# One layer of a hybrid decoder: value tiles between key, query and attention units, attention beside the mLSTM, splits three units ahead, first weights in quarters

## The chip, the cores and the metric

The kernel runs on the 8 NeuronCores of one Trainium2 chip, as one launch of one program; each core takes its own 64 positions of the prompt and one of the 8 sample rows. The time is device microseconds of the slowest core. Nothing is sent between the cores.

## What is computed

```python
h = rmsnorm(x, norm1); z = h @ w_in          # au av | bq bk bv | cq ck cv co | ci cf
a = gelu(au) * (tril(w_s) @ rmsnorm(gelu(av)) + b_s)                # 4 groups x 128
b = sink_attn(rmsnorm(bq), band(rmsnorm(bk)), band(bv), rel_bias)   # 16 heads, window 128
c = rmsnorm(mlstm(cq, ck, cv, ci, cf)) * sigmoid(co)                # 4 heads
x = x + concat(a, b, c) @ w_out
f = (silu(conv(h2 @ w_up)[:, :FF]) * conv(h2 @ w_up)[:, FF:]) @ w_down   # h2 = rmsnorm(x, norm2)
x = x + f
```

D is 2048, FF 5632, the prompt has 512 positions, each of 8 sample rows one. The caches and states of the attention, the mLSTM and the convolution are outputs too. All is float32.

## The kernel before

**Units.** Every core reads all weights, 178 units of 128 x 2048 floats (1,024 KB each): 30 of w_in (`IN_UNITS`), 16 of w_out (unit 30 is the first; `U_OUT`), and 132 of the FFN from unit 46 (`U_FFN`), four of w_up and two of w_down in each of 22 groups. SyncE issues the loads in the order of the units; a load waits until a place of the ring is free (`half_used`, which TensorE counts up by one at the end of each half unit).

**Splits.** A float32 product is made of three products in the fp32r format. For each half unit ScalarE writes `w_hi` (`hi`, line 863) and VectorE the rest, `low` (`lo`, line 1157), which takes the place of the raw weights. TensorE multiplies by w_hi the two parts of the activations, and by low the upper part. w_hi has six slots of a half unit; ScalarE and VectorE split unit u+2 in the turn of their loops in which TensorE works on unit u.

**Kinds of unit.** The keys and values of the mLSTM need many positions: `ck` (2 units) and `cv` (4) are wide tiles (`is_wide`), with 516 tokens. `bk`, `bv` and the four `av` are tiles of the last 198 tokens, `cq` (2) of 70. The rows `bq` (8), `au` (4), `co` (4) and all later units are row units: 70 tokens stand still and the weights pass, 12 matmuls of 512 columns (lines 551 and 555).

**Order.** `IN_UNITS` is the order of the input units, and the tables `PE_STEPS`, `PE_MID` (middle of a unit), `ACT_STEPS`, `DVE_STEPS` and `DVE_MID` say behind which unit each engine does which step of the work between the products. Before, it is: two ck, then cv and cq, then bq, bk, bv, av, au, co. Steps of the mLSTM: `values` turn cv, `keys` turn ck, `c_scores` the products of ck and cq, `c_sums` those with the values, `c_sample` the sample's, `c_norm` the norm of its output. Steps of the attention, in two groups of four head pairs each: `group` turns the bq rows, `scores`, (exponentials on ScalarE), `prob` scales, `turn` transposes, `out` multiplies by the values. `s_*` are the sample row's. Last come the norm of av (`v_turn`, `v_square`, `v_scale`, `v_mix`), and `mix_b`, `mix_a`, `mix_c`, which split the three results into mix_hi and mix_lo for the output product.

Before, the output units begin with the attention's quarters (1 and 2, whose tokens are mix 4 to 12) and end with the mLSTM's (3).

**Buffers.** The ring has 5 places at first, 4 more once cv 3 is done (over h_early), 3 after the tiles (over h_side) and 1 when the output units begin: 13. `free_after`, `place_of` and `load_after` plan them.

```python
    def used_before(k):
        return max(k - SPLITS + 1, 0)
```

Of the kernel before, what the change touches and what calls it, by code (L numbers as in the profile page):

```python
# [28 lines left out]
P = 128  # L29
# [29 lines left out]
IN_UNITS = [("ck", 0), ("ck", 1), ("cv", 0), ("cv", 1), ("cq", 0), ("cv", 2), ("cq", 1), ("cv", 3), ("bq", 0), ("bq", 1), ("bq", 2),  # L59
            ("bq", 3), ("bk", 0), ("bq", 4), ("bq", 5), ("bq", 6), ("bq", 7), ("bv", 0)] + \  # L60
           [(kind, i) for kind in ("av", "au", "co") for i in range(4)]
U_BK, U_BV, U_AV, U_AU, U_CO, U_OUT = 12, 17, 18, 22, 26, 30

TILE_BANK = {("ck", 0): 0, ("ck", 1): 2, ("cv", 0): 4, ("cv", 1): 0, ("cq", 0): 2, ("cv", 2): 4, ("cq", 1): 3, ("cv", 3): 0,
             ("bk", 0): 2, ("bv", 0): 0, ("av", 0): 2, ("av", 1): 0, ("av", 2): 2, ("av", 3): 0}
GROUP_BANK = (3, 1, 3, 1)
OUT_BANK = (0, 3, 2, 1)
# [40 lines left out]
ROWS, ROWS_N = packed([("sel", 4 * P), ("sel_pair", 2 * P), ("bias_i", 1), ("bias_f", 1), ("m_state", 1),  # L108
# [3 lines left out]
def hybrid_layer(nc, io):  # L112
# [63 lines left out]
    av = r_z.take("av", [P, 4, NS])  # L176
    au = r_z.take("au", [P, 4, NT])
# [111 lines left out]
    sel = row("sel").rearrange("p (a n) -> p a n", a=4)  # L289
# [10 lines left out]
    def done(n):  # L300
# [4 lines left out]
                                                              (ring_o, low_o, 1)) for i in range(n)]  # L305
    EARLY_DONE, SIDE_DONE, OWN_DONE = done(IN_UNITS.index(("cv", 3))), half_no(U_AU, 0), half_no(U_OUT, 0)
    unit_in = [s(f"unit_in{i}") for i in range(len(raw_places))]
    first_in_half = [[s(f"first_half{n}{half}") for half in range(2)] for n in range(2)]

    free_after = [0] * RAW + [EARLY_DONE] * RAW_E + [SIDE_DONE] * RAW_H + [OWN_DONE]  # L310
# [7 lines left out]

    def raw(n):
        return raw_places[place_of[n]][0]  # L320

    def landed(n, half):
        if n < 2:
            return first_in_half[n][half], 16
        return unit_in[place_of[n]], 16 * load_no[n]

    def split_at(n, half):

        return w_hi[:, half_no(n, half) % SPLITS, :], raw_places[place_of[n]][1][:, half * HALF:(half + 1) * HALF]
# [62 lines left out]
    def store(eng, dst, src):  # L392
# [6 lines left out]
    PE_MID = {2: ["norm"], 5: ["rows_out"], 7: ["c_scores"]}  # L399
    PE_STEPS = {2: ["gates"], 5: ["keys"], 6: ["values0"], 8: ["values1", "c_outer"], 9: ["c_sums"], 10: ["c_state"],  # L400
                11: ["c_sample"], 13: ["k_norm", "c_norm"], 14: ["group0"], 15: ["scores0"], 18: ["turn0", "v_own"], 19: ["group1"],
                20: ["out0"], 21: ["scores1"], 22: ["s_scores"], 24: ["turn1", "s_turn"], 25: ["out1"], 26: ["s_out"],
                27: ["group2", "v_turn"]}
    ACT_STEPS = {1: ["norm"], 2: ["gates", "gates_log"], 4: ["gates_exp"], 5: ["bias", "decays"], 7: ["values0"], 8: ["values1"],
                 10: ["c_sums"], 11: ["c_state"], 12: ["group0"], 13: ["q_root0", "k_square", "c_square"], 14: ["k_root", "c_root"],
                 16: ["scores0"], 17: ["group1"], 18: ["q_root1"], 19: ["turn0", "v_own"], 22: ["scores1"], 23: ["s_scores"],
                 24: ["v_gelu"], 25: ["turn1"], 26: ["group2"], 28: ["v_square", "u_gelu"], 29: ["group3"]}
# [9 lines left out]

    def after(table, n, name, g):
        table.setdefault(n, []).append((name, g))

    for g in range(NC4):
        n = U_OUT + 3 * NC4 + g
        after(DVE_AFTER, n + 1, "add_mixed", g)
# [58 lines left out]
    def _(pe):  # L482
# [300 lines left out]
        for i, (g, q) in enumerate(OUT_ORDER):  # L783
# [13 lines left out]
            if i == 1:  # L797
                step("v_mix")
# [961 lines left out]
```

## Time and profile before

| what | value |
|---|---|
| median of 3 runs | 692.15 us (691.35 to 692.88) |
| the profiled execution | 691.91 us |
| its span on the slowest core (6) | 690.1 us; the other cores 684.4 to 687.7 |
| TensorE, VectorE, ScalarE busy | 629.9, 563.6, 481.7 us |
| mean granted clock of TensorE, core 6 | 0.968 of 2.4 GHz |
| moved by DMA | 196.12 MB, mean 284 GB/s |

The times in a view are counted from the start of the span. "Busy" of TensorE is modelled, with ends that overlap the next start; so starts are compared with starts.

### The profile page before, as it was taken

To read this page: it belongs to the slowest core of one execution; us is meant where nothing else is said; L and a number is where in the kernel's file an instruction comes from. 1 tells how busy PE (TensorE), PEld (TensorE's weight loads), DVE (VectorE), ACT (ScalarE), POOL (GpSimd) and SP (SyncE) were. 2 spreads that over 40 slices of the span, in tenths; PEclk is the share of its full clock that TensorE was granted. 3 is DMA by queue.
4 is the path that set the end of the run, shared out by engine and by line. 5 is a ranking of instruction groups with operands and counts; after the bars stand their busy time and mean duration, and the time that the engine had idled before them with its cause. 6 is when DMAs were issued, how large, how long until landed. Compare 5 with 4: busy or idle time off the path is not lost.

```text
span 690.1 us, 11011 instructions; the slowest of 8 cores (684.4 to 690.1 us)
## 1 busy us (share of the span) xinstructions
PE 629.9 (91%) x3151; PEld 428.5 (62%) x3151; DVE 563.6 (82%) x823; ACT 481.7 (70%) x693; POOL 25.3 (4%) x54
## 2 busy tenths in 40 slices
PE   3999999968984879988999999999999999989996
PEld 3898998846952546644666666666666666545553
DVE  3787865586867469788999999999999998888886
ACT  3943134446545758778888888888888887777883
POOL 0000001000000000000000000000100000000010
PEclk9999999989896989999999999999999999999999
DMA  8961354996376869999999999999999999999992
GB/s 213 350 219 62 123 170 134 303 292 236 135 233 221 284 218 281 341 317 349 328 333 348 345 342 338 327 349 345 341 340 319 350 348 346 341 317 350 350 343 86
DMA packets 28823, 196.12 MB, mean 284 GB/s; under 512 B 3762, under 2 KB 4282, under 8 KB 5590
## 3 DMA queue, kind: packets, MB, share of 16 engines
q1 hardware_dynamic: 26868, 191.81, 82.2%
q10 hardware_dynamic: 1898, 3.62, 1.8%
q8 instruction: 28, 0.46, 0.3%
q14 instruction: 29, 0.24, 0.2%
HBM read 194.14 MB, written 1.27 MB: 283 GB/s over the span
## 4 chain that ended last, share of the span: by engine, by line
PE 68%; DVE 10%; DMA 7%; ACT 5%; issue 4%; SPq 4%; DVEq 0%; POOL 0%; ACTq 0%; POOLq 0%
PE ps L551 36%; PE ps L555 18%; DMA ring<-units 5%; SPq L453 4%; PE ps L527 3%; DVE low_ring L1157 2%; DMA x<-x 2%; PE ps L535 2%; ACT w_hi L863 2%; PE ps L523 2%; ACT sx L991 1%; PE ps L533 1%; PE ps L825 1%; PE ps L700 1%; DVE sx L1397 1%
## 5 line engine op out<-in xcount | busy, mean ns | idle before, releaser
L1157 DVE TENSOR_TENSOR low_ring<-ring,w_hi 128x1024 fp32r<-128x1024 f32 x156 | 184.0, 1220 | 30.8 <-ACT w_hi L863 30.3
L863 ACT ACTIVATE w_hi<-ring 128x1024 fp32r<-128x1024 f32 x156 | 157.4, 1050 | 43.6 <-PE ps L535 19.1
L1157 DVE TENSOR_TENSOR low_ring_e<-ring_e,w_hi 128x1024 fp32r<-128x1024 f32 x106 | 124.3, 1220 | 20.9 <-ACT w_hi L863 20.9
L551 PE MATMUL ps<-w_hi,h_hi 128*70 128x512 f32 x352 | 139.1, 395 | 2.3 <-ACT w_hi L863 2.3
L551 PE MATMUL ps<-w_hi,h_lo 128*70 128x512 f32 x352 | 138.8, 394 | 0.0
L863 ACT ACTIVATE w_hi<-ring_e 128x1024 fp32r<-128x1024 f32 x106 | 106.5, 1052 | 18.9 <-PE ps L535 8.7
L1157 DVE TENSOR_TENSOR low_ring_h<-ring_h,w_hi 128x1024 fp32r<-128x1024 f32 x72 | 84.7, 1219 | 12.3 <-ACT w_hi L863 12.3
L863 ACT ACTIVATE w_hi<-ring_h 128x1024 fp32r<-128x1024 f32 x72 | 72.0, 1051 | 3.8 <-DMA ring_h<-units 2.7
L551 PE MATMUL ps<-w_hi,gate_hi 128*70 128x512 f32 x176 | 70.3, 400 | 4.2 <-DVE gate_lo L1530 2.2
L551 PEld LDWEIGHTS ps<-w_hi,h_hi 128*70 128x70 f32 x352 | 49.2, 140 | 35.3 <-issue 3.7
L551 PE MATMUL ps<-w_hi,gate_lo 128*70 128x512 f32 x176 | 69.5, 395 | 0.0
L551 PEld LDWEIGHTS ps<-w_hi,h_lo 128*70 128x70 f32 x352 | 49.3, 140 | 31.8 <-issue 0.4
L527 PE MATMUL ps<-h_side,w_hi 128*128 128x396 f32 (+1 forms) x192 | 48.1, 347 | 0.0
L555 PE MATMUL ps<-low_ring,h_hi 128*70 128x512 f32 x136 | 42.4, 393 | 1.3 <-DVE low_ring L1157 1.3
L1518 DVE SCALAR_TENSOR_TENSOR conv<-zp,param,conv 128x68 f32<-128x68 f32 x176 | 39.0, 283 | 2.3
L555 PE MATMUL ps<-low_ring_e,h_hi 128*70 128x512 f32 x116 | 36.9, 399 | 0.8 <-DVE low_ring_e L1157 0.7
L551 PEld LDWEIGHTS ps<-w_hi,gate_hi 128*70 128x70 f32 x176 | 24.9, 141 | 19.5 <-issue 5.7
L1139 POOL COPY zp<-param 128x8 f32<-128x8 f32 x22 | 15.7, 714 | 532.3 <-ACT zp L1078 532.3
L527 PEld LDWEIGHTS ps<-h_side,w_hi 128*128 128x128 f32 x192 | 34.5, 199 | 0.2
L551 PE MATMUL ps<-w_hi,mix_hi 128*70 128x512 f32 x64 | 26.1, 408 | 8.3 <-DVE mix_lo L1461 8.3
L551 PEld LDWEIGHTS ps<-w_hi,gate_lo 128*70 128x70 f32 x176 | 24.8, 141 | 14.3 <-issue 0.4
L535 PE MATMUL ps<-h_side,low_ring 128*128 128x198 f32 (+1 forms) x192 | 33.4, 271 | 0.0
(307 smaller groups left out, 964.1 us busy)
## 6 DMA issues: line engine op xcount, KB each, us to landing
ring<-units SPq DMA_DIRECT2D x76, 1024.0 KB, 14.1
ring_e<-units SPq DMA_DIRECT2D x53, 1024.0 KB, 15.7
ring_h<-units SPq DMA_DIRECT2D x36, 1024.0 KB, 17.2
ring_o<-units SPq DMA_DIRECT2D x11, 1024.0 KB, 18.1
x<-x SPq DMA_DIRECT2D x3, 1032.0 KB, 17.8
ring<-units SPq DMA_DIRECT2D x4, 512.0 KB, 14.8
param<-param ACTq DMA_DIRECT2D x1, 1187.0 KB, 7.5
x<-x SPq DMA_DIRECT2D x2, 516.0 KB, 6.5
```

The lines of the kernel that those rows point to most:

```text
L453: sp.dma_start(raw(u), io["units"][u]).then_inc(unit_in[place_of[u]], 16)
L523: pe.matmul(ps[:, bank(u), 0:S0], w, h_early[:, k, part, :], start=(k == 0 and part == 0), stop=False, skip_group_check=True)
L527: pe.matmul(side_out(u)[:, 0:2 * (XW - a)], w, h_side[:, k, :, a - S0:NS], start=(k == 0), stop=False, skip_group_check=True)
L533: pe.matmul(ps[:, bank(u), 0:S0], w, h_early[:, k, 0, :], start=False, stop=(k == KC - 1), skip_group_check=True)
L535: mm = pe.matmul(side_out(u)[:, 0:XW - a], w, h_side[:, k, 0, a - S0:NS], start=False, stop=(k == KC - 1), skip_group_check=True)
L551: pe.matmul(to, tokens(k, part), upper[:, i * COLS:(i + 1) * COLS], start=(start and part == 0), stop=False, skip_group_check=True)
L555: mm = pe.matmul(to, tokens(k, 0), lower[:, i * COLS:(i + 1) * COLS], start=False, stop=stop, skip_group_check=True)
L700: pe.matmul(ps[0:QN, 4 + a, 0:2 * NK], bq[:, 4 * i + a, 0:QN], kz[:, :, 0:NK], start=True, stop=True)\
L863: nc.scalar.activation(split_at(n, half)[0], raw(n)[:, half * HALF:(half + 1) * HALF], ACT.Copy).then_inc(s("w_hi"), 1)
L1139: nc.gpsimd.tensor_copy(z[:, :, :, QN:QN + 2], conv_state[:, GJ * g:GJ * g + GJ, :, :].rearrange("p b i w -> p i b w"))\
L1157: tt(lower, raw(n)[:, half * HALF:(half + 1) * HALF], upper.bitcast(F32), SUB).then_inc(s("w_lo"), 1)
L1518: o = stt(out=c, in0=zp[:, g % 2, i, b, w:w + ND], scalar=taps[:, GJ * g + b, i, w:w + 1], in1=c, op0=MULT, op1=ADD)
```

## The change

It touches four things.

1. The order of the input units. The wide value tiles stand between others: ck, ck, cv 0, bk, two bq, cv 1, two bq, cq, cv 2, cq, bv, four bq, cv 3, then av, co, au. The step tables follow: the attention's first group runs before the mLSTM's values, which need room of their own now (`v_tok`, one place of the ring in the early region; sx holds one group instead of two).
2. The output units begin with quarter 3 (the mLSTM's) of all four column groups, then 1 and 2, and end with 0.
3. From unit 18 on, splits are made three units ahead, with two more slots of w_hi. The ring gets 5, then 2, 3, 1 and 1 places: 12.
4. Units 0 and 1 are loaded and split in parts of a quarter, a quarter and a half. Two matmuls over copies with an own row each replace eight that spread the rows of the gates.

```diff
-IN_UNITS = [("ck", 0), ("ck", 1), ("cv", 0), ("cv", 1), ("cq", 0), ("cv", 2), ("cq", 1), ("cv", 3), ("bq", 0), ("bq", 1), ("bq", 2),
+IN_UNITS = [("ck", 0), ("ck", 1), ("cv", 0), ("bk", 0), ("bq", 0), ("bq", 1), ("cv", 1), ("bq", 2), ("bq", 3), ("cq", 0),
...
-OUT_ORDER = [(g, q) for g in range(4) for q in (1, 2)] + [(g, 0) for g in range(4)] + [(g, 3) for g in range(4)]
+OUT_ORDER = [(g, 3) for g in range(4)] + [(g, q) for g in range(4) for q in (1, 2)] + [(g, 0) for g in range(4)]
...
-RAW, RAW_E, RAW_H = 5, 4, 3
-SPLITS = 6
+RAW, RAW_E, RAW_H = 5, 2, 3
+SPLITS, SPLITS_E = 6, 2
+U_AHEAD = 18
...
-    free_after = [0] * RAW + [EARLY_DONE] * RAW_E + [SIDE_DONE] * RAW_H + [OWN_DONE]
+    free_after = [0] * RAW + [EARLY_DONE] * RAW_E + [SIDE_DONE] * RAW_H + [VALUES_DONE, OWN_DONE]
...
+    free_after = [0] * SPLITS + [EARLY_DONE] * SPLITS_E
+    hi_place, hi_after = [], []
+    for k in range(2 * UNITS):
+        i = min(range(len(hi_places)), key=lambda place: (free_after[place], place))
+        hi_place.append(i)
+        hi_after.append(free_after[i])
+        free_after[i] = k + 1
...
         load_x(0)
-        load_half(0, 0)
+        load_part(0, 0, COLS)
         load_x(1)
-        load_half(1, 0)
+        load_part(1, 0, COLS)
         load_x(2)
+        load_part(0, COLS, HALF)
+        load_part(1, COLS, HALF)
         load_x(3)
-        load_half(0, 1)
-        load_half(1, 1)
+        load_part(0, HALF, UNIT)
+        load_part(1, HALF, UNIT)
...
-            pe.wait_ge(s("mix_lo"), (2, 1, 1, 3)[q])
+            pe.wait_ge(s("mix_lo"), (3, 2, 2, 1)[q])
...
-        for u in range(U_OUT):
-            if u:
+        for u in range(1, U_OUT):
+            if u < U_AHEAD:
                 hi(u + 2)
+            if u >= U_AHEAD - 1:
+                hi(u + 3)
             for name in ACT_STEPS.get(u, ()):
                 step(name)
```

ScalarE around the softmax of the first attention group, before (w_hi is a pair of splits of one unit, sx the exponentials, q_sq and z_bq the reading of a bq group, p_t the copies of the turned probabilities, q_ms the root for the second group):

```order
L863 ACTIVATE w_hi<-ring 128x1024 x4
L991 ACTIVATE sx,sm<-sx,neg 66x194 x8
L993 ACTIVATE es<-es 66x8
L863 ACTIVATE w_hi<-ring 128x1024 x2
L910 ACTIVATE q_sq<-ps,rs_tok 70x512
L912 ACTIVATE z_bq<-ps,rs_tok 70x512
L863 ACTIVATE w_hi<-ring 128x1024 x2
L985 ACTIVATE q_ms<-q_ms,scale 70x8
L863 ACTIVATE w_hi<-ring 128x1024 x2
L1006 ACTIVATE p_t<-ps 128x132
```

and now:

```order
L896 ACTIVATE w_hi<-ring 128x1024 x4
L1036 ACTIVATE sx,sm<-sx,neg 66x194 x8
L1038 ACTIVATE es<-es 66x8
L896 ACTIVATE w_hi<-ring 128x1024 x4
L955 ACTIVATE q_sq<-ps,rs_tok 70x512
L957 ACTIVATE z_bq<-ps,rs_tok 70x512
L1051 ACTIVATE p_t<-ps 128x132
L1052 ACTIVATE p_t<-ps 66x132
L1051 ACTIVATE p_t<-ps 128x132
L1052 ACTIVATE p_t<-ps 66x132
L1030 ACTIVATE q_ms<-q_ms,scale 70x8
```

The splits of two units (19 and 20) now stand between the exponentials and the reading of the second group, and p_t is copied right behind that. By `hi_after`, the second half of unit 20 waits for half_used 36, the end of cv 3 (unit 17).

TensorE between the sample's scores (param) and the turn of the second group (sx), before; h_own are row units, two pairs of lines each:

```order
L705 MATMUL ps<-param,bq 8x256
L551 MATMUL ps<-w_hi,h_own 70x512 x4
L555 MATMUL ps<-low_ring_e,h_own 70x512 x2
L551 MATMUL ps<-w_hi,h_own 70x512 x4
L555 MATMUL ps<-low_ring_e,h_own 70x512 x2
L551 MATMUL ps<-w_hi,h_own 70x512 x4
L555 MATMUL ps<-low_ring_e,h_own 70x512 x2
L551 MATMUL ps<-w_hi,h_own 70x512 x4
L555 MATMUL ps<-low_ring_e,h_own 70x512 x2
L713 MATMUL ps<-first,sx 128x66
```

and now, with co 2 and co 3 as the row units (nq belongs to the mLSTM's sample, ch_sq to the norm of its output):

```order
L701 MATMUL ps<-nq,first 128x4
L732 MATMUL ps<-param,bq 8x256
L573 MATMUL ps<-w_hi,h_own 70x512 x4
L577 MATMUL ps<-low_ring_e,h_own 70x512 x2
L573 MATMUL ps<-w_hi,h_own 70x512 x4
L577 MATMUL ps<-low_ring_e,h_own 70x512 x2
L573 MATMUL ps<-w_hi_e,h_own 70x512 x4
L577 MATMUL ps<-low_ring,h_own 70x512 x2
L573 MATMUL ps<-w_hi_e,h_own 70x512 x4
L577 MATMUL ps<-low_ring,h_own 70x512 x2
L715 MATMUL ps<-ch_sq,first 128x280
L742 MATMUL ps<-first,sx 128x66
```

The mLSTM's sample step and the norm of its output, which stood far ahead of this place before, now lie around these two units, and the norm stands in front of the turn.

## Rows read from the trace of the kernel before

**Rows 1.** Busy time by stretch, core 6: stretch, length, engines, granted clock, DMA share, GB/s.

```profile
41.66:144.00 102.34, 96.84 (x695) 86.71 (x693) 70.28 (x125) 34.98 (x44) 3.83 (x6) 0.98 0.52 168
144.00:192.00 48.00, 43.77 (x238) 37.25 (x238) 37.91 (x63) 27.80 (x53) 0.00 (x0) 0.86 0.59 210
192.00:251.30 59.30, 38.21 (x171) 23.57 (x170) 36.28 (x56) 33.30 (x67) 0.00 (x0) 0.83 0.70 244
...
340.00:500.00 160.00, 160.00 (x725) 97.50 (x724) 150.58 (x207) 136.61 (x189) 8.86 (x20) 1.00 1.00 340
...
674.00:690.00 16.00, 10.20 (x36) 5.67 (x36) 10.21 (x14) 6.22 (x8) 0.00 (x0) 0.89 0.20 66
```

**Rows 2.** The chain in order of time, output units: start, length, what.

```profile
280.52 0.93 PE ps L551 x4
...
283.30 0.93 PE ps L551 x4
```

**Rows 3.** SyncE's issues in order of time: start, length, how many.

```profile
251.34 0.33 SPq L453 DMA_DIRECT2D ring<-units  x1
...
643.69 3.47 SPq L453 DMA_DIRECT2D ring_e<-units  x1
```

**Rows 4.** The list of TensorE's waits: us in total, times, longest.

```profile
PE ps L551 <- DVE mix_lo L1461: 8.3, 1, 8.3
PE ps L713 <- DVE s L1410: 7.2, 1, 7.2
PE ps L681 <- ACT kv_rs L962: 5.2, 1, 5.2
```

**Rows 5.** Timeline of the first 40 us: start, length, instruction, idle before.

```profile
17.77 0.56 ACT L880 ACTIVATE h_early<-x,scale 128x318 fp32r<-128x318 f32 x1 [2.01 <-DMA x<-x]
...
34.77 0.53 PE L495 MATMUL ps<-h_early,w_hi 128*128 128x318 f32 x2 [1.36 <-DVE h_side L1175]
```

**Rows 6.** Timeline of TensorE: half of cv 0, a narrow tile, the scores behind it.

```profile
41.66 0.48 PE L523 MATMUL ps<-h_early,w_hi 128*128 128x318 f32 x2
...
47.53 1.05 PE L590 MATMUL ps<-sq,first 128*128 128x258 f32 x4
...
187.72 1.79 PE L527 MATMUL ps<-h_side,w_hi 128*128 128x396 f32 x8
...
192.55 2.77 PE L700 MATMUL ps<-kz,bq 128*66 128x388 f32 x8
194.86 1.38 PE L551 MATMUL ps<-w_hi,h_own 128*70 128x512 f32 x4
```

**Rows 7.** Timelines of VectorE and ScalarE, the mLSTM's sample and the first softmax.

```profile
138.46 0.16 DVE L1151 COPY num<-ps 128x4 f32<-128x4 f32 x1
...
142.29 0.68 DVE L1270 TENSOR_REDUCE q_ms<-q_sq 70x8 f32<-70x512 f32 x1
...
157.22 1.96 DVE L1397 SCALAR_TENSOR_TENSOR sx<-ps,bias 66x388 f32<-66x388 f32 x4
...
161.75 1.28 ACT L991 ACT_TABLE_LOAD   x1 [5.77 <-DVE neg L1257]
163.04 0.46 ACT L991 ACTIVATE sx<-sx,neg 66x194 f32<-66x194 f32 x1
...
166.68 1.99 ACT L863 ACTIVATE w_hi<-ring 128x1024 fp32r<-128x1024 f32 x2
...
167.82 2.36 DVE L1157 TENSOR_TENSOR low_ring<-ring,w_hi 128x1024 fp32r<-128x1024 f32 x2 [6.16 <-ACT w_hi L863]
...
170.67 1.77 DVE L1262 TENSOR_TENSOR sx<-sx,sm 66x1552 f32<-66x1552 f32 x1
```

**Rows 8.** The page's DMA issues: count, KB each, median us from issue to landing.

```profile
ring<-units SPq DMA_DIRECT2D x76, 1024.0 KB, 14.1
...
ring<-units SPq DMA_DIRECT2D x4, 512.0 KB, 14.8
```

**Rows 9.** Timeline of TensorE near the end of the span.

```profile
675.73 0.42 PE L551 MATMUL ps<-w_hi,gate_hi 128*70 128x512 f32 x1 [1.98 <-ACT w_hi L863]
```

More of the change, by code:

```diff
@@ L394, in store @@
         eng.dma_start(dst, src).then_inc(s("stored"), 16)
[L399 to L407, printed above, removed]
@@ L408, in hybrid_layer @@
-    DVE_MID = {3: ["gate_rows"], 5: ["rows_out", "decay"], 7: ["c_scores"], 16: ["scores0"], 17: ["prob0"], 19: ["turn0"],
-               22: ["scores1"]}
-    DVE_STEPS = {2: ["gates"], 4: ["g_scale"], 5: ["keys"], 7: ["v_diag"], 8: ["c_outer"], 12: ["c_sample", "q_sum0"],
-                 13: ["q_scale0"], 14: ["k_norm", "group0"], 17: ["q_sum1"], 18: ["q_scale1"], 19: ["group1"],
-                 20: ["c_norm", "out0"], 23: ["prob1", "s_scores"], 24: ["s_prob"], 25: ["turn1", "s_turn"], 26: ["out1"],
-                 27: ["s_out", "a_wm"], 29: ["v_scale"]}
@@ L415, in hybrid_layer @@
-    AFTER = 12
+    PE_MID = {2: ["norm"], 17: ["turn0"]}
+    PE_STEPS = {2: ["gates"], 3: ["rs_turn"], 6: ["k_norm"], 8: ["rows_out"], 10: ["keys", "group0"], 12: ["c_scores"], 13: ["v_own"],
+                14: ["scores0"], 17: ["out0"], 18: ["values0", "group1"], 19: ["values1", "c_outer"], 20: ["c_sums"],
+                21: ["scores1"], 23: ["c_state", "c_sample", "s_scores"], 25: ["c_norm", "turn1"], 26: ["group2", "s_turn", "out1"],
+                27: ["s_out", "v_turn"]}
+    ACT_STEPS = {1: ["norm"], 2: ["gates"], 3: ["gates_log"], 5: ["k_square"], 7: ["gates_exp"], 8: ["k_root"], 9: ["group0"],
+                 10: ["q_root0", "bias", "decays"], 14: ["v_own"], 16: ["scores0"], 17: ["group1", "turn0", "q_root1"],
+                 19: ["values0"], 20: ["values1"], 21: ["c_sums"], 23: ["scores1"], 24: ["c_state"], 25: ["c_square"],
+                 26: ["turn1", "s_scores", "c_root", "group2"], 27: ["co_sig", "v_gelu"], 28: ["v_square0"],
+                 29: ["v_square1", "mix_c", "mix_b"]}
@@ new lines, in hybrid_layer @@
+    DVE_MID = {6: ["gate_rows"], 10: ["decay"], 17: ["prob0", "turn0"]}
+    DVE_STEPS = {2: ["gates"], 4: ["rs_tok"], 7: ["g_scale"], 8: ["k_norm"], 9: ["rows_out", "q_sum0"], 10: ["q_scale0"],
+                 11: ["keys", "group0"], 13: ["c_scores"], 15: ["scores0"], 17: ["q_sum1", "q_scale1", "ones", "out0", "v_diag"],
+                 19: ["group1"], 20: ["c_outer"], 22: ["scores1"], 24: ["prob1", "c_sample"], 25: ["s_scores"],
+                 26: ["turn1", "s_prob"], 27: ["s_turn", "out1", "c_norm"], 28: ["s_out", "mix_c", "a_wm"],
+                 29: ["v_scale", "split_c", "split_b"]}
@@ L416, in hybrid_layer @@
+    AFTER = 13
     ACT_AFTER, DVE_AFTER = {}, {}
@@ L488, in first_tiles @@
                     upper, lower = split_at(u, half)
-                    pe.wait_ge(s("w_hi"), half_no(u, half) + 1)
+                    part = 2 * min(q, 2) + u + 1
+                    pe.wait_ge(s("first_hi"), part)
                     for k in range(4 * q, 4 * q + 4):
@@ L1457, in step @@
                 tt(mix[:, 0:4, :], mix[:, 0:4, :], au[:], MULT).then_inc(s("mix_a"), 1)
-        def split_mixed(n, tiles):
-            dve.wait_ge(s("mix_hi"), n)
-            tt(mix_lo[:, tiles, :], mix[:, tiles, :], mix_hi[:, tiles, :].bitcast(F32), SUB).then_inc(s("mix_lo"), 1)
-        for u in range(U_OUT):
-            if u:
+        for u in range(1, U_OUT):
+            if u < U_AHEAD:
                 lo(u + 2)
+            if u >= U_AHEAD:
+                lo(u + 3)
             for name in DVE_MID.get(u, ()):
                 step(name)
+            if u == U_AHEAD - 1:
+                lo(u + 3)
             if u == 1:
```

354 lines of the change are left out of this document (206 added, 148 removed).

## The prediction

> **What bounds the kernel now.** The profiled execution took 691.9 us, the median of the runs is 692.15. I make the sum against 691.9 and add 0.2 at the end.
>
> I read the stages first. From 340 to 500 us TensorE is busy all the time and so are the DMA engines, at 340 GB/s [rows 1]. Which of them sets the end? A unit of weights is 1,024 KB (1.049 MB): 3.08 us at 340 GB/s. TensorE needs 2.78 us for it (two units start at 280.52 and 283.30) [rows 2]. TensorE is the faster one and eats the lead of the ring; the loads set the end. Loads finish at about 674 (the share of DMA falls to 0.20 in the stretch that starts there) [rows 1], TensorE 12 us later. The load of unit 43 is issued at 251.34, as soon as output unit 30 is done, and no place was free before it; the last one, unit 177, at the end of the row of 643.69 [rows 3]. So 135 units take 674 - 251.3 = 422.7 us, 3.13 each. Hence the rule of this forecast: **end = (time at which unit 30 is done) + (units not yet asked for) x 3.13 + about 16 us of tail.** Whatever brings unit 30 forward moves the end; whatever TensorE gains behind it does not.
>
> What holds unit 30 back is TensorE. Between 41.66 and 251.3 it is idle for 5.5 + 4.2 + 21.1 = 30.8 us (stretch less busy time) [rows 1]; the list of waits names most: 8.3 for mix_lo at the first output unit, 7.2 at the second attention turn, 5.2 at the norm of the keys [rows 4]. DMA was at 0.52 to 0.70 meanwhile [rows 1], so loads would follow. The granted clock in these stretches (0.98, 0.86, 0.83) means that the lower level, 1.2 GHz, held for 2 x (0.02 x 102 + 0.14 x 48 + 0.17 x 59) = 38 us; I take some 21 of them to lie in the waits and 17 in work at half rate, 8.5 us lost, 1.7 for each of five waits (those three, the first turn and the sample's turn).
>
> **The change, part by part.**
>
> *First weights by quarters.* Last time ScalarE waited 2.01 us for an x piece at 17.77, and TensorE 1.36 us at 34.77 for the last columns of h [rows 5]. Now 0.5 MB less lies ahead of the third x piece (1.5 us), and the first squares (1.9 us of ScalarE) fill the hole instead of following it. Walked through, the last h piece is complete at 33 instead of 37 us, and TensorE, then continuously busy from 12.2, ends the two tiles at 37.7 instead of 41.66: **-3.9**. Bounds: 0 (the small transfers gain nothing) and -4.5.
>
> *The rows' spreading* (eight small matmuls become two, one transpose goes elsewhere): 3.0 us to 1.8, **-1.2**.
>
> *The new order.* Prices: wide tile 11.8 (half of one is 41.66 to 47.53), narrow tile 4.8 (187.72 to 192.55), row unit 2.8, scores 2.3 [rows 2, 6]; splits of a unit 2.0 on ScalarE and 2.3 on VectorE, score reading 4.5 (157.22 to the table load at 161.75), exponentials 4.9 with the load of 1.28 (161.75 to 166.68), probabilities 2.3 (1.77 and small steps), c_sample 3.8 (138.46 to 142.29) [rows 7]. Work is unchanged, so only waits count. I followed the three queues unit by unit; where TensorE still waits:
> - Gates 0.9 as before; q_scaled behind the reading of cv2, 1.7; v_own behind the score products of the mLSTM, 1.1.
> - turn0 in the middle of cv3. From the start of scores0 TensorE has 2.3 + 2.8 + 2.8 + 5.9 = 13.8 us of work. The chain: VectorE ends a split 2.2, reads 4.5, ScalarE's exponentials 3.7 (no load, Exp was used last), its split of unit 19 2.0, VectorE's half split 1.2, probabilities 2.3 = 15.9. Wait 2.2.
> - out0 behind cv3. ScalarE splits unit 20 **before** it copies the first group and p_t, and the second half has to wait for a w_hi slot that cv3 itself frees. Half a split 1.0, group1 1.3, p_t 0.8: wait 3.1, new.
> - c_norm behind co 3. From scores1: VectorE's tile reading and split 3.5, scores 4.5, exponentials with a load 4.9, split 2.0, half split 1.2, probabilities 2.3, c_sample 3.8, square 0.4 = 22.8, against TensorE's 2.3 + 4 x 2.8 + 3.0 of steps = 16.5: wait 6.3. turn1 behind it needs VectorE's first step on the sample's scores, which stands behind another split: 1.8.
> - First output unit: from the end of au 2, half a split, the second squares, root with a load, mix_hi, v_scale, mix_lo = 6.7 against one unit: wait 3.9 instead of 8.3.
>
> Together 21.0 instead of 30.8: **-9.8**. Four of them exceed 2 us, so the clock costs 4 x 1.7 instead of 5 x 1.7: **-1.7**. What is late next is the mLSTM's norm.
>
> *Places.* The ring has twelve places where it had thirteen, so at the end of unit 30 only unit 42 can be asked for: one more unit behind it, **+3.1**. The five places in the input units cost nothing while a load has four units of time: the shortest such interval is 14.6 us (asked at the end of bv, needed for cv3), longer than the page's median to landing in a saturated queue, 14.1 [rows 8].
>
> *Splits three ahead.* They remove waits of 2.3 us behind the output units, but those lie behind unit 30 and under the loads: 0. At the end TensorE waited 1.98 us for a split that ScalarE made only after the gate's arithmetic [rows 9]; now that split stands ahead of it: **-1.0** (0 to -2).
>
> *Hops.* My chains have no time between instructions on different engines; a half split of ScalarE ends at about 167.68 (half of the pair at 166.68) and VectorE starts on it at 167.82 [rows 7], 0.15 us later, and some thirteen such hops lie on the path: **+2.0**.
>
> Sum: -3.9 - 1.2 - 9.8 - 1.7 + 3.1 - 1.0 + 2.0 = **-12.5**. 691.9 - 12.5 = 679.4, with 0.2 for the median **679.6**.
>
> A switch of ScalarE's function table is 1.28 us in the row (161.75), and the exponential starts 0.01 us behind it [rows 7]. The Trainium skill (ScalarE: Activation LUTs, What ACT_TABLE_LOAD costs) puts a switch at about 2.66 us, 1.38 of drain included. By that figure the two switches on TensorE's waits (Exp before c_norm, root before mix_lo) would make the time 2.8 us longer, 682.4; the row decides for 1.28.
>
> **Rivals.**
>
> *A: forecast*, the loads set the end and about ten us of waiting go. Time 675 to 684. Chance 0.55.
>
> *B: more of the waits stay.* For it speaks that the biggest wait I find (8.1 us at c_norm and turn1) is of the old kind, a softmax in light units, and that my clock term is an estimate. If each of the four longer waits is 2 us longer, 679.6 + 8 = 687.6; range 684 to 690.5. Chance 0.14.
>
> *F: the quarters come late.* The start depends on small pieces: the x pieces of 516 KB and the halves of 512 KB now compete with quarters of 256 KB, and if each quarter takes as long to land as a half did, ScalarE waits as before and the start gives nothing: 679.6 + 3.9 = 683.5 (680 to 686). For it: the halves took 14.8 us in the median from issue to landing, as long as whole units [rows 8]; against it: that was time in a queue, and the bytes ahead are fewer. Chance 0.08. The Trainium skill (DMA: Bandwidth & Descriptors, its rule on batching) speaks for it: it wants at least 1 MiB in a DMA for 75% of the peak.
>
> *C: TensorE sets the end.* Then the lost place costs nothing: 679.6 - 3.1 = 676.5, and with all of the tail and no hops 673. Against it: 3.08 us for a load and 2.78 for its matmuls [rows 1, 2]. Chance 0.08 (670 to 677).
>
> *D: slower.* The splits three ahead stand in front of the steps in both queues. I found this once (out0). If each of the four waits has a further pair of splits in its chain that I put beside it, each grows by 2.0 + 2.3 us: 4 x 4.3 = 17.2, 679.6 + 17.2 = 696.8. It decides from three of them on (12.9). For it: ScalarE's second half split can always be held by TensorE's current unit. Against: the orders I walked have it in only one place. Chance 0.08.
>
> *E: no change*, within 0.2% (1.4 us, about what a measurement of this kernel tells from nothing): 690.8 to 693.5, where B and D meet. Chance 0.04. The remaining 0.03 lies below 670.
>
> **Range.** 671 to 689 leaves out D, E, the upper edge of B and the lowest 0.03: a little under 0.2. Faster by over 0.2%: A, B, C, F and the rest, 0.88; within: 0.04; slower 0.08.
>
> **What the new profile would show.** Two first tiles done at about 38; the wait for mix_lo about 4 us; a new wait of about 3 us at the first out product, before av 0; the longest wait, 6 us, on ch_sq or the turn behind it; unit 30 done at about 235 to 238; DMA full from there to about 661; 15 fewer us of idle or slow TensorE before unit 30. Wrong would be: DMA share under 0.95 between 300 and 600 (then C), waits of TensorE for w_hi or low_ring in the row units (then the places or D), or the first tiles still ending at 41.

## The result: 0.8% slower, and what the new profile shows

The changed kernel took 697.99 us in the median of 4 runs (697.25 to 699.0), the one before 692.51 (691.35 to 693.29): ratio 1.0081, 95% interval 1.006 to 1.0103. The forecast was 679.6. The profiled execution took 697.25 us, its span is 695.7 us. First the cores: span and mean granted clock.

```profile
core 4: 692.8 us, clock 0.960
core 5: 686.9 us, clock 0.964
core 6: 695.7 us, clock 0.921
core 7: 693.8 us, clock 0.930
```

Before, all eight cores had 0.968 to 0.973. Now two of them stand at 0.92 and 0.93 and set the time. Busy time by stretch on core 6, in the columns of [rows 1], with PE, PEld, DVE, ACT and POOL:

```profile
37.20:144.00 106.80, 103.14 (x626) 89.08 (x625) 81.16 (x135) 48.24 (x71) 1.75 (x5) 0.90 0.50 181
144.00:192.00 48.00, 41.71 (x253) 39.68 (x252) 26.40 (x48) 17.48 (x25) 2.06 (x1) 0.86 0.38 135
192.00:245.69 53.69, 42.84 (x212) 26.99 (x211) 42.85 (x68) 36.43 (x74) 0.00 (x0) 0.88 0.93 289
...
340.00:500.00 160.00, 160.00 (x682) 97.76 (x681) 140.95 (x196) 129.41 (x179) 5.30 (x18) 0.91 0.99 334
...
674.00:690.00 16.00, 14.18 (x65) 8.52 (x64) 12.43 (x21) 9.66 (x16) 0.73 (x2) 1.00 0.39 141
```

TensorE is idle for 3.7 + 6.3 + 10.9 = 20.8 us up to unit 30, where it was 30.8 [rows 1]. But its clock over the first stretch is 0.90 instead of 0.98. The first tiles were done at 37.05 (41.66 before), the start of cv 0:

```profile
36.97 0.25 PE L525 MATMUL ps<-h_side,low_ring 128*128 128x198 f32 x1
37.05 0.48 PE L546 MATMUL ps<-h_early,w_hi 128*128 128x318 f32 x2
```

The list of TensorE's waits (total, times, longest) has the waits of the forecast, one by one, against those of [rows 4]:

```profile
PE ps L715 <- ACT ch_sq L1002: 6.3, 1, 6.3
...
PE ps L573 <- DVE mix_lo L1331: 3.6, 1, 3.6
PE ps L752 <- ACT p_t L1052: 3.3, 1, 3.3
PE ps L742 <- DVE sx L1327: 3.0, 1, 3.0
PE ps L604 <- DVE z_bq L1352: 2.0, 1, 2.0
...
PE ps L742 <- DVE s L1493: 0.9, 1, 0.9
PE ps L624 <- ACT gate_part L963: 0.9, 1, 0.9
PE ps L710 <- DVE decay L1434: 0.5, 1, 0.5
```

Their sum is 20.5 us; the forecast had 21.0. And yet unit 30 was done at 245.69, where SyncE asks for unit 42, and not at 235 to 238. SyncE's issues (start, length, how many):

```profile
245.69 3.56 SPq L474 DMA_DIRECT2D ring_h<-units  x2
...
653.98 0.33 SPq L474 DMA_DIRECT2D ring_e<-units  x1
```

Where did the time go? Into the clock. Five stretches of core 6 chosen by it (columns as above):

```profile
85.60:95.80 10.20, 10.20 (x44) 10.20 (x45) 6.58 (x18) 3.27 (x5) 0.00 (x0) 0.50 0.47 168
109.50:119.70 10.20, 10.20 (x45) 10.20 (x45) 4.99 (x13) 2.11 (x2) 0.00 (x0) 0.50 0.32 127
253.60:324.50 70.90, 69.08 (x291) 43.53 (x290) 56.30 (x73) 50.67 (x65) 0.42 (x2) 0.81 0.96 315
327.90:414.00 86.10, 86.10 (x344) 52.84 (x343) 70.57 (x103) 66.66 (x92) 1.97 (x10) 0.81 0.94 316
420.00:500.00 80.00, 80.00 (x363) 48.78 (x362) 74.17 (x105) 68.48 (x97) 3.73 (x10) 1.00 0.99 341
```

Two different things are to be seen. In the first two TensorE works without a pause at the lower level, 1.2 GHz: it is the tile cq 0 and the start of cv 2, and cq 1 and bv. In the kernel before, 13.6 of the 35.4 us at the lower level ahead of unit 30 lay in idle time (means over the cores); now it is 3.4 of 41.7. The next two are at a level that no row of before shows, 0.81, from just after unit 30 to 414 us. In the chain (start, length) a unit takes 3.15 us there, and 2.75 at full clock:

```profile
282.85 1.05 PE ps L573 x4
...
286.00 1.05 PE ps L573 x4
...
424.97 0.92 PE ps L573 x4
...
427.72 0.92 PE ps L573 x4
```

3.15 is more than the 3.08 of a load [rows 1], and the loads ran at 315 instead of 341 GB/s, so on this core TensorE sets the pace while the level lasts. Cores 6 and 7 have it together from 254 on, cores 2 and 3 from 647 on, 0, 1, 4 and 5 not at all.

What stood in front of the first low stretch? TensorE's timeline from 83 us, core 6: the small products for the gates' rows (83.70 to 85.50), and the 16 positions of cq 0, a tile of 70 tokens, in matmuls of 140 and 70 columns:

```profile
83.70 0.38 PE L635 MATMUL ps<-first,gates 4*128 4x4 f32 x4 [0.27 <-ACT kv_rs L1010]
83.94 0.58 PE L637 MATMUL ps<-g_s,rows 4*128 4x2 f32 x4
84.39 0.95 PE L639 MATMUL ps<-row_copies,first 4*128 4x280 f32 x3
...
85.50 1.96 PE L550 MATMUL ps<-h_side,w_hi 128*128 128x140 f32 x8
87.26 1.85 PE L558 MATMUL ps<-h_side,low_ring 128*128 128x70 f32 x8
88.92 1.96 PE L550 MATMUL ps<-h_side,w_hi 128*128 128x140 f32 x8
...
105.67 1.04 PE L661 MATMUL ps<-first,ck 128*128 128x128 f32 x8
108.69 0.44 PE L604 MATMUL ps<-first,z_bq 70*128 70x70 f32 x4 [1.98 <-DVE z_bq L1352]
```

In front of the second: transposes of ck, 1.98 us of waiting for the query group, its four transposes, and cq 1.

A narrow tile beside small products did not always do this. In the kernel before, cq 1 stood between the transposes of ck and those of cv, with cv 2 right in front of them and no wait, and took 3.57 us at full clock on all eight cores. On core 6:

```profile
93.10 1.10 PE L527 MATMUL ps<-h_side,w_hi 128*128 128x140 f32 x8
```

**A measure for the rest.** For each core I take, from the records, when unit 30 was done (the issue of the load that waited for it), TensorE's idle time before that, and its *slow work*: busy time times (1 - granted clock), added up. Means over the eight cores, in us; "last stretch" is from unit 30 to the end of the span. Chips are numbered in the order of the experiments; the first is that of the result above.

| kernel, chip | unit 30 | idle | slow work | last stretch |
|---|---|---|---|---|
| before, first | 248.0 | 43.1 | 10.9 | 438.4 |
| changed, first | 244.2 | 32.1 | 19.2 | 446.9 |
| changed, third | 243.4 | 31.9 | 18.8 | 444.7 |
| changed, fifth | 243.0 | 32.6 | 17.8 | 444.5 |

From before (first chip) to changed (third): idle -11.2, slow work +7.9, work at full clock -1.3, together -4.6 at unit 30; the last stretch +6.3. That is the whole result: +1.7 without the level of 0.81.

### The profile page after: what moved, and what is told of

It is laid out like the page before. It is cut to its first block, busy times and chain, and to the rows that moved or that the text cites. A ratio compares the mean times of both kernels' runs of the same rounds, so it can differ in the third digit from the quotient of the medians.

```text
span 695.7 us, 11007 instructions; the slowest of 8 cores (686.9 to 695.7 us)
## 1 busy us (share of the span) xinstructions
PE 653.1 (94%) x3139; PEld 448.9 (65%) x3139; DVE 564.7 (81%) x827; ACT 484.3 (70%) x696; POOL 21.7 (3%) x54
## 4 chain that ended last, share of the span: by engine, by line
PE 79%; DMA 7%; DVE 5%; ACT 4%; issue 3%; SPq 1%; DVEq 0%; ACTq 0%
PE ps L573 39%; PE ps L577 19%; PE ps L550 5%; DMA ring<-units 4%; PE ps L558 3%; DMA x<-x 3%; PE ps L546 3%; DVE low_ring L1214 1%; ACT w_hi L896 1%; PE ps L556 1%; ACT sx L1036 1%; PE ps L858 1%; PE ps L727 1%; DVE sx L1480 1%; PE ps L619 1%
## 5 line engine op out<-in xcount | busy, mean ns | idle before, releaser
L573 PE MATMUL ps<-w_hi,h_hi 128*70 128x512 f32 x264 | 107.0, 405 | 0.0
L573 PE MATMUL ps<-w_hi,h_lo 128*70 128x512 f32 x264 | 106.7, 404 | 0.0
L573 PE MATMUL ps<-w_hi,gate_hi 128*70 128x512 f32 x132 | 54.5, 413 | 3.9 <-DVE gate_lo L1606 3.9
L1214 DVE TENSOR_TENSOR low_ring_e<-ring_e,w_hi 128x1024 fp32r<-128x1024 f32 x28 | 33.1, 1221 | 10.8 <-ACT w_hi L896 10.8
L1214 DVE TENSOR_TENSOR low_ring_e<-ring_e,w_hi_e 128x1024 fp32r<-128x1024 f32 x26 | 30.7, 1221 | 7.2 <-ACT w_hi_e L896 7.2
L896 ACT ACTIVATE w_hi<-ring_e 128x1024 fp32r<-128x1024 f32 x28 | 28.4, 1057 | 11.4 <-PE ps L558 6.0
L573 PE MATMUL ps<-w_hi_e,h_hi 128*70 128x512 f32 x88 | 35.6, 405 | 0.0
L573 PE MATMUL ps<-w_hi_e,h_lo 128*70 128x512 f32 x88 | 35.6, 404 | 0.0
L1214 DVE TENSOR_TENSOR low_ring<-ring,w_hi_e 128x1024 fp32r<-128x1024 f32 x28 | 33.1, 1220 | 0.4 <-ACT w_hi_e L896 0.2
L558 PEld LDWEIGHTS ps<-h_side,low_ring 128*128 128x128 f32 x192 | 33.3, 223 | 0.0
## 6 DMA issues: line engine op xcount, KB each, us to landing
ring_e<-units SPq DMA_DIRECT2D x27, 1024.0 KB, 12.3
```

The costliest lines, as they stand in the source:

```text
L558: mm = pe.matmul(side_out(u)[:, 0:XW - a], w, h_side[:, k, 0, a - S0:NS], start=False, stop=(k == KC - 1), skip_group_check=True)
L573: pe.matmul(to, tokens(k, part), upper[:, i * COLS:(i + 1) * COLS], start=(start and part == 0), stop=False, skip_group_check=True)
L896: nc.scalar.activation(split_at(n, half)[0], raw(n)[:, half * HALF:(half + 1) * HALF], ACT.Copy).then_inc(s("w_hi"), 1)
L1214: tt(lower, raw(n)[:, half * HALF:(half + 1) * HALF], upper.bitcast(F32), SUB).then_inc(s("w_lo"), 1)
```

## Experiments

The theories: **C** (clock), the new order puts small products beside the tiles of cq, and the clock falls on work; **T** and **P** (tail and place), splits three ahead and the lost place lengthen the last stretch; **L** (limit), the level of 0.81 made the slowest core slow. Rivals: **W**, the clock falls for waits alone; **R**, three ahead is needed; **O**, the new order costs by itself.

**Second chip: four variants of the changed kernel.** Splits two ahead:

```diff
-SPLITS, SPLITS_E = 6, 2
-U_AHEAD = 18
+SPLITS, SPLITS_E = 6, 0
+U_AHEAD = 100
...
-        n = U_FFN + unit_of("up", g, 3) + (1 if 0 < g < NG - 1 else 0) + 1
+        n = U_FFN + unit_of("up", g, 3) + (1 if 0 < g < NG - 1 else 0)
```

> The changed kernel with splits two units ahead everywhere, six slots of w_hi as before, and still twelve places. Three theories, against 698.0 for the changed kernel and 692.5 for the one before. T (the tail): in the changed kernel the last unit is done 11.4 us after the last load lands (core 0), before it was 8.1, since the last gate's lower part stands behind a split of one unit more; with two ahead the tail is about 3 us shorter on every core, the stretch from unit 30 to the end 442 instead of 445, and the time about 695. L (the limit): what costs most on the slowest core is the granted clock of 0.81 that a pair of cores shows for about 160 us; if the splits three ahead bring it (TensorE's row units closer together), no core shows it here and the slowest core comes to 689 to 691. R (rival): three ahead helped the row units, and without it TensorE waits for w_hi behind unit 30: 699 to 702.

With the thirteenth place (`RAW_E` 3):

> As the run with splits two ahead, with the unit that the two slots of w_hi took given back to the ring: thirteen places. P (a place is one load in front of the end, as the forecast had it): 3.1 us less than with twelve places from unit 30 to the last landing (426 instead of 429 to 431, as in the kernel before), and 3 us off the time. Rival (the places cost nothing, the extra time from unit 30 to the last landing is lower clock): no difference between the two within 1 us.

The gates' rows in the middle of cv 2:

```diff
-    PE_MID = {2: ["norm"], 17: ["turn0"]}
+    PE_MID = {2: ["norm"], 10: ["rows_out"], 17: ["turn0"]}
...
-    DVE_MID = {6: ["gate_rows"], 10: ["decay"], 17: ["prob0", "turn0"]}
+    DVE_MID = {6: ["gate_rows"], 10: ["rows_out", "decay"], 17: ["prob0", "turn0"]}
```

> The changed kernel with the small products of the gates' rows (rows_out) put back into the middle of cv 2, away from the tile cq 0 that followed them. C (clock): waits before unit 30 fell by 13 us as forecast, but TensorE works 10 us more at reduced clock, because steps of small products stand directly beside the 70-token tiles of cq, whose matmuls are short; apart from each other they did not make the clock fall in the kernel before. Then the lower clock from about 86 to 96 us goes or shrinks to one short stretch, unit 30 is done 3 to 5 us earlier (core 6: 241 to 243 instead of 245.6), the time 694 to 696. Rival W: the clock falls for the waits alone, wherever the small products stand: unit 30 unchanged within 1 us, 697 to 699.

More columns in cq:

```diff
+                    if a == M0:
+                        pe.matmul(side_out(u)[:, 2 * NT:2 * NT + 2 * P], w, h_side[:, k, :, 0:P], start=(k == 0), ...
```

> The changed kernel with extra work: beside each matmul of the two cq tiles that uses w_hi, another one of 256 columns with the same weights, whose result nobody reads (it adds nothing to the output). At full clock it costs 16 x 0.11 = 1.8 us per tile. C (clock): the tile of 70 tokens is what the clock falls on; filled, it stays up, and the tile takes 5.3 us instead of 6.8 although it does more work, cv 2 and bv behind them run at full clock, and unit 30 is done 3 to 6 us earlier. W (the clock falls for the waits alone): both tiles take longer by 1.8 us or more, unit 30 is done 3.6 us or more later, 700 to 702.

Measured: 709.7, 709.8, 710.0 and 719.7 us, the kernel before 715.6. On this chip every core of the four variants showed 0.81 for 147 to 295 us in the profiles; the kernel before has no profile here, but mean clocks of 0.89 to 0.94 in 11 of 13 executions. So the level comes without splits three ahead too, which L had held possible as its cause, and with it the expected times failed. The slowest core (3) of the variant with thirteen places, a stretch of its last part (PE, PEld, DVE, ACT, POOL, clock, DMA):

```profile
340.00:500.00 160.00, 160.00 (x660) 97.77 (x659) 138.23 (x194) 127.35 (x177) 4.16 (x18) 0.86 1.00 337
```

TensorE and the loads are both busy in all of it, so this row doesn't tell which sets the end. The end does: on this core the last load lands at 672.1 and the span ends at 707.4, 35 us later, where it is 12 to 16 without the level. From unit 30 to the last landing thirteen places took 430.3 us and twelve 434.2, in the mean, but TensorE was behind the loads and the time was the same. What the profiles also show is the part before unit 30, where the level plays almost no part: unit 30 at 238.7 with two ahead (idle 29.2, slow work 17.1), at 241.8 with the rows moved (slow work 17.2), cq 0 there in 3.5 us at full clock on all eight cores. The filled tile split the cores: on four the clock stayed at 1.00 from 80 to 125 us, on the other four it fell, to 0.68 to 0.91 in the first 20 of these. The same stretches on core 1:

```profile
84.00:96.00 12.00, 11.73 (x86) 10.62 (x85) 9.72 (x20) 6.41 (x9) 0.00 (x0) 1.00 0.65 207
106.00:118.00 12.00, 10.59 (x85) 10.62 (x86) 7.54 (x17) 3.18 (x3) 0.00 (x0) 1.00 0.46 162
```

and the first of them on core 3:

```profile
84.00:96.00 12.00, 11.73 (x69) 11.23 (x69) 6.86 (x13) 5.21 (x7) 0.00 (x0) 0.72 0.49 165
```

Slow work fell to 15.8 in the mean and the extra columns took it back (unit 30 at 245.2). So a tile of few columns is part of the cause, but filling it is no cure. The wait of 1.98 us in front of cq 1 stood on all eight cores, and on six of them the filled cq 1 ran at full clock (5.5 us): that wait alone does not bring the clock down. The added matmuls write into the bank of cq's result, and the kernel's output is then not the reference's; only the time is read.

**Third chip: the changed kernel again, two parts of the change in the kernel before, and a first sum.**

> The changed kernel again, beside the one before on the same chip. L (the limit decides): on the first chip only the changed kernel showed a granted clock of 0.81, and it was 0.8% slower; on the second chip the kernel before showed it too, on all cores, took 715.6, and relatives of the changed kernel 709.7. If the limit falls on both kernels here, TensorE sets the end of both, nothing that the change gains before unit 30 is taken back by the loads, and the changed kernel is 0.4 to 1.0% faster (3 to 7 us); if it falls on the changed one alone, it is slower again by 0.5 to 1%; if on neither, the cores without it on the first chip say: 681 to 692 for the slowest, a change of at most 0.5%. O (rival: the new order itself costs): slower by 0.5 to 1% whatever the clock shows.

Measured 693.68 against 692.44 us, ratio 1.002 (1.0004 to 1.0036). The profile has 0.81 on no core, and the mean clocks of the other nine executions (0.953 and more) leave no room for a long stretch of it. The loss of 0.8% was 0.2% here, less than the 0.5 to 1% of rival O.

Splits two ahead, thirteen places and the rows moved, together:

> The changed kernel with splits two units ahead, thirteen places, and the small products of the gates' rows back in the middle of cv 2. Each was run alone on the second chip: unit 30 done at 238.9 (two ahead), 241.8 (rows moved) in the mean over the cores, against 244.2 on the first chip for the changed kernel. C (clock) and T (tail) add: unit 30 at 236 to 237, TensorE's work at reduced clock before it 15 us or less, 5 to 8 us less time than the changed kernel on this chip. Rival: the clock's periods move to other steps and the sum is no better than two ahead alone: unit 30 at 238 to 240, 3 to 4 us less.

678.94 us, ratio 0.9802 (0.9769 to 0.9834): 14.7 under the changed kernel, more than expected. Unit 30 at 235.2, idle 29.0, slow work 13.5, last stretch 439.2.

In the kernel before, the quarters alone (the hunks on `load_part`, `hi_first` and `lo_first`):

> The kernel before with one part of the change: units 0 and 1 loaded and split in a quarter, a quarter and a half, with the first squares in front of the third h piece. S (the start as forecast): on core 6 the two first tiles were done at 41.8 before and 37.2 after; here too 4 us earlier, and the end 4 us earlier. Rival S0: over all eight cores the change was only from 39.9 to 38.5, since four cores stood at 37 to 38 before as well; so the start gives about 1.4 us in the mean and the time changes by 1 to 2 us. Rival F: small transfers come late, nothing or a loss.

691.81 us, ratio 0.9985 (0.9967 to 1.0003): not to be told from nothing. The first tiles were done at 38.5 in the mean, 39.5 without the quarters (the next run), but unit 30 at 248.9 and 248.7.

In the kernel before, twelve places (`RAW_E` 3 for 4):

> The kernel before with twelve places in the ring instead of thirteen, nothing else. P: where the loads set the end (no limit), one more load stands behind unit 30: from unit 30 to the last landing 429 instead of 426 us, time +3.1 (695.6 against 692.5). L: where the limit is on, TensorE sets the end, a place costs nothing, and the two kernels agree within 1 us, as the runs with twelve and thirteen places did on the second chip (709.7 and 709.8).

696.19 us, ratio 1.0045 (1.003 to 1.006): a place is worth 3.75 us. From unit 30 to the last landing 429.9 us instead of 426.1 (first chip) and 426.7 (the quarters, this chip).

**Fourth chip: one more step, and the three of the second chip without the level.** The best so far, and the scaling of the first query group in the middle of cv 2:

```diff
-    DVE_MID = {6: ["gate_rows"], 10: ["rows_out", "decay"], 17: ["prob0", "turn0"]}
+    DVE_MID = {6: ["gate_rows"], 10: ["q_scale0", "rows_out", "decay"], 17: ["prob0", "turn0"]}
```

> The best kernel so far (splits two ahead, thirteen places, gates' rows in the middle of cv 2; 678.9 on the third chip) with the scaling of the first query group moved from behind VectorE's reading of cv 2 to the middle of that unit. TensorE waits 2.0 us for it in front of cq 1, and the clock then stands at half for about 10 us through cq 1 and bv. C (clock): with the wait gone the small products and cq 1 lie closer together and the 10 us shrink as well: 2 us of wait and 2 to 4 of clock, 674 to 676. W (the wait alone): 2 us, 677. Rival K: without the wait the row of small products and the 70-token tile still bring the clock down, and VectorE's own reading comes later: no gain within 1 us.

> Splits two units ahead in the changed kernel, twelve places, once more, since on the second chip the limit lay over all comparisons. Where no 0.81 shows: the last stretch (unit 30 to the end) 442.3 us as in the kernel before with twelve places, instead of 444.7 with splits three ahead; unit 30 at 239 instead of 243.5. So 693.7 - 2.4 - 4.7 = 686.6, about 0.9% under the kernel before. Rival R (three ahead is needed behind unit 30): not under 691.

> The same with thirteen places, once more. Where no 0.81 shows, the place is worth what it was in the kernel before (696.2 against 692.4): 3.5 to 4 us, so 683. Rival: within 1 us of the run with twelve places, as on the second chip.

> The changed kernel with the small products of the gates' rows in the middle of cv 2, once more. Where no 0.81 shows: unit 30 at 241.5 instead of 243.5, TensorE's work at reduced clock before it 16 to 17 us instead of 18.8, time 691 to 692, 0.2% under the kernel before. Rival W (the clock falls for the waits alone): 693 to 694.

The kernel before took 699.3 us on this chip. Measured, in this order: 676.96 (ratio 0.9694, 0.965 to 0.9739), 688.64 (0.9856, 0.983 to 0.9883), 689.5 (0.9878, 0.9838 to 0.9918), 696.53 (0.9973, 0.9949 to 0.9998). On this chip the loads came at 335 to 337 GB/s between 340 and 640 us, on the third and fifth at 339 to 341, which makes all last stretches here longer. Two ahead gives what T said, and more; R is out. The rows alone: unit 30 at 240.6, idle 33.0, slow work 14.7, where the changed kernel has 243.4, 31.9 and 18.8 on the third chip. No wait went but one of 0.3 us in front of the rows, and the clock recovered: cq 0 took 3.5 us at full clock on all eight cores, which W does not allow. But cq 1 stayed at 5.9 to 6.8 us on six of them. The thirteenth place shortened the last stretch (445.9 to 443.8), but unit 30 came 1.1 later and the time did not move: inconclusive here. The query group's step gave more than its wait: unit 30 at 228.8, slow work 7.4, where the kernel without it had 235.2 and 13.5 on the third chip.

**Fifth chip: the changed kernel, its clock moves alone, and the best, on one chip.** "Clock only" is the changed kernel with the two moves into the middle of cv 2 and nothing else.

> The changed kernel a third time, as the yardstick of this chip. Without any 0.81: 1 to 2 us over the kernel before, as on the third chip (693.7 against 692.4), TensorE's idle time before unit 30 at 32, its work at reduced clock there 18 to 19. If the 0.81 goes with the kernel (theory L1) it shows here in most executions of the changed kernel and in none of the one before; if with the chip (L2), in both or in neither.

> The changed kernel with only the two moves that concern the clock: the small products of the gates' rows in the middle of cv 2, and the scaling of the first query group in the middle of cv 2 too. Splits three ahead and twelve places stay. C: the two periods of low clock at 85 to 120 us go but for a short one, unit 30 at 234 to 236 instead of 243.5, the time 8 us under the changed kernel on this chip, and 1% under the one before. W (the moves save only the wait of 2.0 us): 2 us.

> The changed kernel with splits two ahead, twelve places, on the same chip as the changed kernel itself: unit 30 about 4 us earlier, the last stretch 2.4 shorter, so 6 to 7 us less than the changed kernel. Rival R (three ahead is needed behind unit 30): within 2 us of it.

> Both moves, and splits two ahead with thirteen places. On top of the clock moves alone: the last stretch 439 instead of 444.7 and unit 30 some 4 us earlier (the half split that waited for cv 3 is gone), so 8 to 10 us less, and 2.5 to 3% under the kernel before.

| kernel, fifth chip | median us | ratio to before (95%) | unit 30 | idle | slow work | last stretch |
|---|---|---|---|---|---|---|
| before | 693.7 | | | | | |
| changed | 694.0 | 0.9996 (0.9968 to 1.0024) | 243.0 | 32.6 | 17.8 | 444.5 |
| clock only | 684.0 | 0.9858 (0.9778 to 0.9937) | 234.6 | 30.8 | 11.0 | 444.5 |
| two ahead, 12 places | 686.3 | 0.9884 (0.9822 to 0.9947) | 238.8 | 29.3 | 17.2 | 442.3 |
| both moves, two ahead, 13 places | 671.1 | 0.9666 (0.9607 to 0.9725) | 228.3 | 27.7 | 7.9 | 438.7 |

The two moves are worth 10.0 us (8.4 at unit 30 in the mean of the cores), of which 1.8 are idle time; both tiles of cq took 3.5 to 3.6 us on all eight cores. The expectation gave W 2 us. That is too little, though, if the clock falls for waits, since the second move takes a wait away: for cq 1 this run does not separate the wait from the small products behind it. Splits two ahead are worth 7.7, and R is out again. The last row beats both kernels by 3.3%. In it, on the slowest core (7), cq 0 and cq 1 on TensorE's timeline:

```profile
85.60 1.01 PE L549 MATMUL ps<-h_side,w_hi 128*128 128x140 f32 x8
86.45 1.02 PE L557 MATMUL ps<-h_side,low_ring 128*128 128x70 f32 x8
87.30 1.10 PE L549 MATMUL ps<-h_side,w_hi 128*128 128x140 f32 x8
...
102.89 1.04 PE L660 MATMUL ps<-first,ck 128*128 128x128 f32 x8
...
103.98 1.10 PE L549 MATMUL ps<-h_side,w_hi 128*128 128x140 f32 x8
```

The same eight matmuls take 1.0 us where they took 1.96, and the stretches are at full clock:

```profile
85.00:106.00 21.00, 21.00 (x158) 20.16 (x157) 16.95 (x35) 10.65 (x14) 0.00 (x0) 1.00 0.61 196
106.00:115.00 9.00, 9.00 (x68) 8.73 (x68) 7.66 (x17) 4.24 (x4) 0.00 (x0) 1.00 0.60 220
```

**The end, three ahead and two ahead.** From the last landing to the end of the span the changed kernel takes 15.2 us (third chip) and 16.0 (fifth), the two other variants with three ahead and no 0.81 14.5 and 15.1, the one before 12.3, those with two ahead 11.8 to 12.7. ScalarE and TensorE in the changed kernel on the third chip (core 5; last landing 675.8):

```profile
671.04 2.01 ACT L896 ACTIVATE w_hi<-ring_h 128x1024 fp32r<-128x1024 f32 x2 [0.39 <-DMA ring_h<-units]
...
676.46 0.32 ACT L1152 ACTIVATE conv<-conv 128x136 f32<-128x136 f32 x1 [2.07 <-DVE conv L1594]
676.68 1.99 ACT L896 ACTIVATE w_hi<-ring 128x1024 fp32r<-128x1024 f32 x2
678.58 0.30 ACT L1158 ACTIVATE gate_hi<-gate 128x140 fp32r<-128x140 f32 x1
...
680.66 0.42 PE L573 MATMUL ps<-w_hi,gate_hi 128*70 128x512 f32 x1 [2.33 <-DVE gate_lo L1606]
```

and with two ahead on the fifth (core 2; last landing 671.3):

```profile
669.18 0.32 ACT L1151 ACTIVATE conv<-conv 128x136 f32<-128x136 f32 x1 [2.06 <-DVE conv L1593]
669.40 1.99 ACT L895 ACTIVATE w_hi<-ring_h 128x1024 fp32r<-128x1024 f32 x2
670.59 0.42 PE L572 MATMUL ps<-w_hi,gate_hi 128*70 128x512 f32 x1 [1.80 <-ACT w_hi L895]
671.30 0.30 ACT L1157 ACTIVATE gate_hi<-gate 128x140 fp32r<-128x140 f32 x1
```

Where the loads set the pace, a step behind the split of unit u+3 waits for the landing of unit u+3, one load later than behind u+2. The last gate's silu comes 0.7 us behind the last landing, instead of 2.1 ahead of it, and TensorE waits for the gate.

## Why the prediction was wrong

*Bound and rule: right.* The end was unit 30 plus the units not asked for, wherever the level of 0.81 was absent: 426 to 427 us from unit 30 to the last landing with thirteen places, 428 to 430 with twelve, and 431 to 436 on the fourth chip with its slower loads. The DMA share was 0.98 between 300 and 600 us, so the sign that the forecast named for its C is not there. The rule fails where the level of 0.81 holds, since a unit then takes 3.15 us.

*The start, -3.9: too large.* On core 6 it came as said (4.6). But before, four cores had their first tiles at 37 to 38 already; the mean moved by 1.4, and the run with the quarters alone, 1.0 us earlier at the first tiles, shows nothing at unit 30 or the end. I had taken one core's delay for the kernel's.

*Rows' spreading, -1.2: right.* The small products took 2.9 us on core 6 before (81.90 to 84.82) and take 1.8 now (83.70 to 85.50).

*Waits, -9.8, and hops, +2.0: the waits right, the hops not borne out;* 20.5 instead of 21.0, and each of the four long ones within 0.8. Idle time fell by 11.2 in the mean, 1.1 of it ahead of the first tiles. The other 10.1 stand against 9.8 less 2.0 for the hops, so the hops did not cost what the forecast gave them. Its chain to c_norm adds up to 22.6 and not 22.8, which changes nothing; with 1.28 us for the table load it came out at the 6.3 that was measured.

*Clock, -1.7: this step failed.* It was +6 to +8 us: 17.8 to 19.2 on three chips, where the kernel before had 10.9 and its two relatives on the third chip 11.6 and 12.4. I priced the lower clock by the number of long waits, as if only a wait brought it down and what it costs lay behind that wait. The order was changed from units to units of other widths, and I had followed its waits but not what TensorE does between them. Shown: two moves that leave all the work in place, and take 1.8 us of idle time, take 6.8 us of slow work and 10.0 us of time away. Moving the rows alone, which takes away no more than a wait of 0.3 us, brought cq 0 from 4.1 to 6.9 us (mean 5.4, three chips) to 3.5 on all cores. Not shown: which neighbour of cq weighs how much, as filling the tile gave both outcomes, and for cq 1 what share the wait in front of it has. It is not the wait alone, as the filled cq 1 shows, and small products beside a narrow tile are not enough either, as cq 1 in the kernel before shows.

*Places, +3.1: right in kind,* 3.75 measured in the kernel before, nothing in the time where TensorE sets the end, and not to be seen in the time on the fourth chip.

*Splits three ahead, -1.0 at the end: wrong in sign,* +2 to +4, about 3.0. I looked at which step stands behind which split, and not at which load that split waits for. Before unit 30 they cost too: without them idle time is 3 us less, the wait that I had found at out0.

*Sum.* Forecast -12.5. Measured without the level of 0.81: -4.6 + 6.3 = +1.7 in the mean, +1.2 in the time on the third chip. Of the 14.2 us between, 9.6 are the clock term; 4.2 lie in the last stretch, where the tail alone accounts for 4.0 (+3.0 for -1.0).

*The level of 0.81* did the rest on the first chip: cores 6 and 7 need 450.1 and 449.3 us for the last stretch, the four cores without it 444.2 to 446.4. It goes with the chip and the execution rather than with the kernel: on the second all kernels had it, on the third the changed kernel had no long stretch of it in ten executions, and on the fifth the mean clocks (0.925 to 0.932) say that it struck a pair of cores in three executions of the kernel before (699.4 to 703.1 us) and in none of the changed one. Why it took the changed kernel in four of four on the first chip, and the other in none, stays open.

*Rivals of the forecast.* Its B fails, as the waits went as forecast. Its D (slower) has the right sign, but not the mechanism: no further split pairs stood in the chains. Its E (690.8 to 693.5, no change) is about where the third and fifth chip ended. Its F (quarters late) had the right gain for the start, nothing, for another reason: there was little to give.

## To carry to other kernels

When units of work change places, write down for each stretch not only who waits but what TensorE does in it: here small products, a short wait and a tile of few columns in one row cost up to twice their time, and the dense work behind them paid too. Try them one by one in the middle of dense units, and read the granted clock there. Where loads set the pace, each unit of look-ahead in the splits moves all the steps behind them later by about one load; the room is better spent on a place in the ring. And read a delay on all cores before you price its removal.

## What was not expected of the hardware

The records show TensorE at a third level, 0.8125 of the full clock, on pairs of cores at a time (6 and 7, 2 and 3), for 160 us in one piece on core 7 of the first chip and in pieces of 4 to 23 us on the second. The Trainium skill (TensorE: Matmul & The Clock Gate, Part 1) has a level of 13/16, 1.95 GHz, as a peak-current limit on a whole die under dense load. The level agrees. In the traces here it was held by pairs, and on the third to fifth chip all eight cores mostly ran without it. Seven executions there, of the kernel before and of the one with the quarters (718 to 756 us, none with a trace), had mean clocks of 0.80 to 0.94 on all four cores of one die, which would fit a whole die. What sets the level off stays open. The kernel before took 23 us more on the second chip than on the first, so times of two chips say nothing beside each other, and even a ratio moves: the same two kernels stand 0.8% apart on the first and 0.0% on the fifth.
